# A fused two-block transformer kernel: linear attention's first decays and last head, the latent norms and the latent attention drains moved into neighbouring products, adaLN strips moved into the first feed-forward product, and the last output tile taken by halves

**Trace summary.** How to read it: one execution, slowest core, us unless ns; L and a number is a source line. 1 busy time by engine, 2 the same in 40 slices (tenths; PEclk the granted TensorE clock), 3 DMA queues, 4 the chain that set the end, 5 groups by cost and what they waited for, 6 DMA issues and landing times.

```text
span 2779.9 us, 36795 instructions
## 1 busy us (share of the span) xinstructions
PE 2688.7 (97%) x15334; PEld 2345.7 (84%) x15334; DVE 1743.1 (63%) x2079; ACT 1225.9 (44%) x1664; POOL 12.5 (0%) x24
## 2 busy tenths in 40 slices
PE   8989999999999999999999999999999999999998
PEld 6889877888978878888888888888998799899876
DVE  7866686767675577764445544456656656755764
ACT  6436444443444433444443343445343544544543
POOL 0000000000000000000000000000000000000000
PEclk9989999999999999999999999999999999999999
DMA  9987825888778347855555555555555555755233
GB/s 336 370 303 253 290 70 194 305 287 277 239 268 201 106 151 275 290 177 187 191 188 191 197 189 189 191 199 186 182 182 171 170 181 188 222 184 168 77 122 121
DMA packets 317033, 574.71 MB, mean 207 GB/s; under 512 B 22447, under 2 KB 61687, under 8 KB 315592
## 3 DMA queue, kind: packets, MB, share of 16 engines
q1 hardware_dynamic: 314034, 561.50, 60.5%
q0 software_dynamic: 2368, 10.77, 1.2%
q10 hardware_dynamic: 470, 0.16, 0.0%
HBM read 568.17 MB, written 4.21 MB: 206 GB/s over the span
## 4 chain that ended last, share of the span: by engine, by line
PE 85%; DVE 7%; DMA 3%; ACT 3%; issue 1%; SPq 0%; ACTq 0%; DVEq 0%
PE tile_ps L975 79%; PE misc_ps L975 5%; DVE w_lo L1988 2%; DMA w_raw<-in_w_mem_kv 2%; ACT w_hi L1503 1%; DMA w_raw<-in_w_in 1%; DVE probs_t L2079 1%; PE misc_ps L1307 1%; DVE strip_wide L2079 1%; PE misc_ps L1142 0%; DVE stats L2304 0%; PE misc_ps L1386 0%; DVE probs_t L2059 0%; ACT mem_t L1716 0%; DVE nsa_probs L2300 0%
## 5 line engine op out<-in xcount | busy, mean ns | idle before, releaser
L1988 DVE TENSOR_TENSOR w_lo<-w_raw,w_hi 128x1024 fp32r<-128x1024 f32 x866 | 1018.1, 1217 | 831.2 <-ACT w_hi L1503 828.7
L1503 ACT ACTIVATE w_hi<-w_raw 128x1024 fp32r<-128x1024 f32 x866 | 866.1, 1048 | 1203.1 <-PE tile_ps L975 1143.7
L975 PE MATMUL tile_ps<-w_hi,h_hi 128*128 128x512 f32 x1440 | 449.2, 393 | 7.9 <-DVE w_lo L1988 7.1
L975 PE MATMUL tile_ps<-w_hi,h_lo 128*128 128x512 f32 x1440 | 444.7, 390 | 0.0
L975 PE MATMUL tile_ps<-w_lo,h_hi 128*128 128x512 f32 x1440 | 444.5, 390 | 0.0
L975 PEld LDWEIGHTS tile_ps<-w_hi,h_hi 128*128 128x128 f32 x1440 | 268.6, 189 | 64.3 <-DVE w_lo L1988 8.8
L975 PEld LDWEIGHTS tile_ps<-w_lo,h_hi 128*128 128x128 f32 x1440 | 270.9, 188 | 56.9
L975 PEld LDWEIGHTS tile_ps<-w_hi,h_lo 128*128 128x128 f32 x1440 | 270.8, 188 | 56.7
L975 PE MATMUL tile_ps<-h_hi,w_hi 128*128 128x256 f32 x1776 | 298.1, 287 | 17.1 <-DVE h_lo L2363 8.9
L975 PE MATMUL tile_ps<-h_hi,w_lo 128*128 128x256 f32 x1776 | 294.7, 285 | 0.0
L975 PE MATMUL tile_ps<-h_lo,w_hi 128*128 128x256 f32 x1776 | 293.8, 285 | 0.0
(11 more groups left out here) (380 smaller groups left out, 2439.8 us busy)
## 6 DMA issues: line engine op xcount, KB each, us to landing
w_raw<-in_w_in SPq DMA_DIRECT2D x89, 1024.0 KB, 5.3
w_raw<-in_ffn_w_in SPq DMA_DIRECT2D x88, 1024.0 KB, 5.1
w_raw<-in_ada_w SPq DMA_DIRECT2D x80, 1024.0 KB, 5.1
w_raw<-in_w_out SPq DMA_DIRECT2D x48, 1024.0 KB, 5.1
w_raw<-in_ffn_w_down SPq DMA_DIRECT2D x44, 1024.0 KB, 5.1
w_raw<-in_b_w_in SPq DMA_DIRECT2D x33, 1024.0 KB, 5.2
w_raw<-in_a_w_in SPq DMA_DIRECT2D x32, 1024.0 KB, 5.6
w_raw<-in_w_kv SPq DMA_DIRECT2D x24, 1024.0 KB, 5.0
```

The lines of the kernel that those rows point to most:

```text
L975: return nc.tensor.matmul(o, l, r, start=start, stop=stop, skip_group_check=True)
L1503: f(w_hi[s_ % 2][:, hf], w_raw[r % 4][:, hf], ACT.Copy).then_inc(cut_hi, 1)
L1988: ins = v.tensor_tensor(w_lo[s_ % 2][:, hf], w_raw[r % 4][:, hf], f32(w_hi[s_ % 2][:, hf]), ALU.subtract)
```

**Timings so far.**

| what | value |
| --- | --- |
| median of 3 runs | 2782.33 us (2782.01 to 2783.64) |
| profiled execution | 2781.68 us, span 2779.9 us, granted clock 0.987 |
| PE busy | 2688.7 us, 97% of the span |
| DVE busy | 1743.1 us, 63% |
| ACT busy | 1225.9 us, 44% |
| chain that ended last | PE 85%, DVE 7%, DMA 3%, ACT 3% |

**Task.**

```python
h = rmsnorm(x, norm_mix_g) * (1 + scale_m) + shift_m     # the six mod rows: silu(c) @ ada_w + ada_b
p_q, p_k, p_v, p_g, p_gk, p_cq, p_ckv, p_kr, p_ga, p_gb = split(h @ w_in)
log_a = log_sigmoid(p_gk @ gla_gk_w + gla_gk_b) / 16
o = gla_chunked(q, k, v, log_a)                          # gated linear attention, 4 heads
y_gla = (rmsnorm(o, gla_onorm_g) * silu(p_g)) @ gla_wo
q_lat = rmsnorm(p_cq, mla_q_norm_g) @ mla_wuq            # latent of 512, 16 heads x (128 + 64 rotary)
kv = rmsnorm(p_ckv, mla_kv_norm_g) @ mla_wukv            # latent of 512
y_mla = mla_attention(q_nope, rope(q_rope), k_nope, rope(p_kr), v_m) @ mla_wo
x = x + gate_m * ((sigmoid(p_ga) * y_gla + sigmoid(p_gb) * y_mla) @ w_out)
h = rmsnorm(x, norm_ffn_g) * (1 + scale_f) + shift_f
x = x + gate_f * swiglu(h, ffn_w_in, ffn_w_down)
# second block: a pooling layer and a sparse-attention layer with memory attention, then
out = rmsnorm(x + concat(y_nsa, y_mem) @ w_out_2[1], final_g)
```

**Patch.** In linear attention, decays 0 and 1 move into the last tile of `gla_v`, and the last head's output into the first piece of `gla_g`. `mla_cq` and `mla_ckv` become mode "N"; their norms take sums of squares by rows on ACT out of PSUM, scale the rows while they are copied, and PE turns them to feature-major by eight transposes each inside the next products. The last four steps of each latent attention go into the next products (`mla_qn1` and `mla_qr1`, or `mla_wo`). The strips of `mla_ckv` and `w_out` go to `ffn_in0`; a strip's total is turned by four transposes and reduced by DVE, where PE multiplied it by a column of ones. The last tile of `w_out` and of `nsa_out` is computed in its last piece token half by token half, and the final norm, scaling and store follow per half. ACT and DVE get steps to match, most of them left out here.

```diff
-            Product("gla_k", 2, 4, rider=2), Product("gla_v", 4, 4, mode="N", rider=2),
+            Product("gla_k", 2, 4, rider=2), Product("gla_v", 4, 4, mode="N", rider=2, flat=True),
...
-            Product("mla_cq", 1, 4), Product("mla_ckv", 1, 4, rider=1),
+            Product("mla_cq", 1, 4, mode="N"), Product("mla_ckv", 1, 4, mode="N"),
...
-PRODUCTS += [Product("mla_wo", 4, 4, mode="N", rider=2, flat=True), Product("w_out", 4, 4, mode="N", rider=2)]
+PRODUCTS += [Product("mla_wo", 4, 4, mode="N", rider=2, flat=True), Product("w_out", 4, 4, mode="N", flat=True)]
 for _h, _n in enumerate(FFN_PARTS):
-    PRODUCTS += [Product(f"ffn_in{_h}", 2 * _n, 4, mode="N", flat=True), Product(f"ffn_down{_h}", 4, _n, mode="N")]
+    PRODUCTS += [Product(f"ffn_in{_h}", 2 * _n, 4, mode="N", flat=True, rider=0 if _h else 4), Product(f"ffn_down{_h}", 4, _n, mode="N")]
...
+        def drained(steps, hf):
+            for do in steps[:-4]:
+                do()
+            a, b, c, d = steps[-4:]
+            return [lambda: (a(), b()), lambda: (c(), d())] if hf else [a, b, lambda: (c(), d())]
         def in_groups(steps, sizes):
...
             for k in range(4):
-                sp.wait_ge(out_ready[k % 2], k // 2 + 1)
-                cs = slice(k // 2 * (D // 2), (k // 2 + 1) * (D // 2))
-                sp.dma_start(out[0, k % 2 * P:(k % 2 + 1) * P, cs], out_rows[:, k % 2, cs]).then_inc(st_out, 16)
+                tt, half = k // 2, k % 2
+                sp.wait_ge(out_ready[half], tt + 1)
+                cs = slice(half * (D // 2), (half + 1) * (D // 2))
+                sp.dma_start(out[0, tt * P:(tt + 1) * P, cs], out_rows[:, tt, cs]).then_inc(st_out, 16)
             sp.wait_ge(st_out, 64)
...
-                        for c in range(g.kc):
+                        by_halves = g.name in LAST_BY_HALVES and (tb, q) == g.order[-1]
+                        if by_halves:
+                            for k in range(q * g.kc, q * g.kc + g.kc):
+                                for s_, v_ in chunk_ready(k) if tb == 0 and chunk_ready else ():
+                                    pe.wait_ge(s_, v_)
+                            for tt in range(TT):
+                                for c in range(g.kc):
+                                    for a, (wi, xx) in enumerate(passes):
+                                        last = mm(ps[:, tt * 512:tt * 512 + g.width],
+                                                  xx(tb, q * g.kc + c)[:, tt * P:(tt + 1) * P], w[wi][:, c, 0:g.width], False,
+                                                  c == g.kc - 1 and a == len(passes) - 1)
+                                if tt == 0:
+                                    last.then_inc(half_done, 1)
+                        for c in range(0 if by_halves else g.kc):
                             k = q * g.kc + c
                             begin, end = k == 0, k == g.kp * g.kc - 1
...
-                pe.wait_ge(ada_done, 4 * (a - g.a0 + g.d0 + 1) + per(i, 4 * n))
+                d = a - g.a0 + g.d0
+                pe.wait_ge(ada_done, 4 * (d + 1) + per(i, 4 * n))
+                if d:
+                    pe.wait_ge(ada_read, d + per(i, n))
                 for b in range(BLK):
-                    last = mm(bank[3][:, bass.ds(per(i, BLK * n) + BLK * a + b, 1)],
-                              ada_acc[ada_buffer(g, a)][:, b * P:(b + 1) * P], ones[:, 0:1], True, True)
+                    last = nc.tensor.transpose(bank[3][:, b * P:(b + 1) * P], ada_acc[ada_buffer(g, a)][:, b * P:(b + 1) * P], ident)
                 last.then_inc(ada_sum, 1)
...
-            product("gla_v", *h)
...
+            product("gla_v", *h, between=placed({13: lambda: decays(0), 14: lambda: decays(1)}))
...
-            decays(0)
-            decays(1)
...
-            gla_output(GLA_H - 1)
...
             woven, last = in_next_tile([lambda hd=hd: turn_head(hd) for hd in range(GLA_H)], 0, 0)
-            product("gla_g", *h, between=woven)
+            pe.wait_ge(gl_red, 2 * GLA_H - 1)
+            product("gla_g", *h, between=[lambda: gla_output(GLA_H - 1)] + woven[1:])
             product("gate_a", *h, between=last, peel=True)
...
+            def turn_latent(name):
+                all_taken(pe, G[f"mla_{name}"])
+                if name == "ckv":
+                    pe.wait_ge(nm_lo, N["cq"].c0 + N["cq"].n)
+                turn_tile(latent[name], misc_ps[0]).then_inc(lat_turned, 1)
             product("mla_cq", *h)
-            product("mla_ckv", *h)
-            norm("cq")
+            product("mla_ckv", *h, between=placed({2: lambda: turn_latent("cq")}))
             product("mla_kr", *h)
-            norm("ckv")
-            product("gate_b", *h)
+            product("gate_b", *h, between=placed({1: lambda: turn_latent("ckv")}))
+            pe.wait_ge(nm_lo, N["ckv"].c0 + N["ckv"].n)
             all_taken(pe, G["mla_kr"])
...
-                product(f"mla_qn{hf}", *q_op, ready=done("cq"))
-                product(f"mla_qr{hf}", *q_op)
+                product(f"mla_qn{hf}", *q_op, ready=done("cq"), between=drain[0:2])
+                product(f"mla_qr{hf}", *q_op, between=drain[2:3])
                 turn = rotations(f"mla_q{hf}", cst("rot_mla"), [mla_qr[:, c, :] for c in range(BLK)], f"mla_qr{hf}")
                 product(f"mla_k{hf}", *kv_op, ready=done("ckv"), between=[lambda: (turn[0](), turn[1]()), lambda: (turn[2](), turn[3]())])
                 product(f"mla_v{hf}", *kv_op)
                 all_taken(pe, G[f"mla_k{hf}"])
                 pe.wait_ge(rp_done, ROPE0[f"mla_q{hf}"] + BLK)
-                attention(f"mla{hf}", f"mla_v{hf}")
+                drain = drained(attention_steps(f"mla{hf}", f"mla_v{hf}"), hf)
...
-            product("mla_wo", *o, ready=fin("mla1"), between=woven)
+            product("mla_wo", *o, chunk_ready=lambda k: fin(f"mla{k // HALF_H}") if k % HALF_H == 0 else [],
+                    between=drain + woven[2:])
...
+            def latent_rows(name):
+                n, dst = N[name], latent[name]
+                def take(i, tb, g, ps, tk):
+                    for tt in range(TT):
+                        act.wait_ge(nm_sq, n.a0 + tt)
+                        f(sq_out[:], ps[:, tt * NT:(tt + 1) * NT], ACT.Square, accum_out=row_var[:, tt:tt + 1]).then_inc(nm_sq, 1)
+                    act.wait_ge(nm_var, n.k + 1)
+                    f(row_rs[:, 0:TT], row_var[:, 0:TT], ACT.Sqrt).then_inc(nm_std, 1)
+                    act.wait_ge(lat_root, 1 + (name == "ckv"))
+                    act.wait_ge(piece_done, G["gla_wo"].p1)
+                    for tt in range(TT):
+                        last = f(dst[:, tt, :], ps[:, tt * NT:(tt + 1) * NT], ACT.Copy, scale=row_rs[:, tt:tt + 1])
+                    last.then_inc(tk, 1)
+                return take
...
+            ada_reads = [0]
+            def read_ada(d):
+                if d < ada_reads[0]:
+                    return
+                ada_reads[0] += 1
+                a = STRIP_TILES + d
+                dve.wait_ge(ada_sum, d + 1)
+                v.tensor_reduce(mod[:, BLK * a:BLK * a + BLK], in_chunks(bank[3]), AX.X, ALU.add).then_inc(ada_read, 1)
...
+                def halves_of_last(tb, g, ps, tk):
+                    cs, n, t = slice(tb * NT, (tb + 1) * NT), LAST_BY_HALVES[name], g.t0 + tb
+                    for tt in range(TT):
+                        half = ps[:, tt * NT:(tt + 1) * NT]
+                        if tt == 0:
+                            dve.wait_ge(half_done, n)
+                        else:
+                            tile_is_done(dve, g, 0, tb)
+                        if gated:
+                            ins = v.tensor_tensor(gated_sum[:, tt, :], half, gate_row[:, cs], ALU.mult)
+                            if tt == 0:
+                                own.wait(ins)
+                            else:
+                                ins.then_inc(tk, 1)
+                                dve.wait_ge(taken[t % 2], t // 2 + 1)
+                            ins = v.tensor_tensor(x[:, tt, cs], x[:, tt, cs], gated_sum[:, tt, :], ALU.add)
+                            if tt == 0:
+                                ins.then_inc(half_added, 1)
+                            else:
+                                ins.then_inc(row_added, 1)
+                                dve.wait_ge(row_added, sums_ + tb + 1)
+                        else:
+                            ins = v.tensor_tensor(x[:, tt, cs], x[:, tt, cs], half, ALU.add)
+                            if tt == 0:
+                                ins.then_inc(half_added, 1)
+                                dve.wait_ge(half_added, n)
+                            else:
+                                ins.then_inc(tk, 1)
+                                dve.wait_ge(taken[t % 2], t // 2 + 1)
+                            v.tensor_tensor(out_rows[:, tt, cs], x[:, tt, cs], final_row[:, cs], ALU.mult).then_inc(row_gained, 1)
+                            scale_out(tt)
```

(145 more changed lines are left out.)

33 lines of the change are left out of this document (8 added, 25 removed).

**After the run.**

| | before | after |
| --- | --- | --- |
| median | 2782.89 us of 4 runs (2782.01 to 2783.64) | 2735.22 us of 4 runs (2733.74 to 2737.34) |
| span of the profiled execution | 2779.9 us | 2735.6 us |
| PE busy | 2688.7 us | 2665.6 us |
| mean granted clock | 0.987 | 0.992 |

The profiled execution after is the slowest of its four, and its span is 44.3 us shorter; what follows is counted in the two traces. PE's busy time fell by 23.1 us, and its time without work by 44.3 - 23.1 = 21.2 us.

What follows compares the result with a forecast made beforehand. PE was taken to bound almost the whole kernel. Terms of 6 + 3 + 9 + 12 + 4.5 + 1.5 = 36 us saved led to a forecast of 2746 us, 8 times in 10 between 2737 and 2758.

Steps and rivals of the forecast that it cites:

- PE bounds the kernel: Almost the whole kernel: PE busy 97% of the span, 85% of the chain; the change pays where PE stands still between products.
- The first decays: Ahead of linear attention: PE idle for 6.5 us and a lowered clock after it; 6 us taken as saved.
- The last head: At the last head's output: PE idle for 3.1 us; 3 us taken as saved.
- The latent norms: From the start of mla_cq to the end of gate_b: 153.0 us would become 140.8, 12 us saved.
- The two drains: Ends of both latent attentions: about 5 us each with the clock's share, 9 us for both, the second being in lumps.
- The end: Output store: half leaves before PE ends, 3 us, and shorter scaling ahead of it, about 1.5 us; 4.5 us saved.
- Strip totals and strips: Strip totals by transpose and strips in ffn_in0: they move work that DVE hides there; 1 to 2 us saved.
- The other side: Woven steps behind weight cutting make PE wait longer inside products, its clock falling: about 2790 us; slower by over 0.2%: 0.03.

**Why the direction was right and the size too small.**

**What the gain is.** The kernel went from 2782.89 to 2735.22 us (47.7 us; 44.3 us between the two profiled spans), 1.8 us below the forecast's range of 2737 to 2758 us, because PE no longer stands still at the joins between products, and because the work behind each join no longer runs at a lowered clock. In the traces PE is idle for 21.2 us less, and the mean granted clock is 0.992 in place of 0.987. Undoing one part of the changed kernel at a time shows it: with the first decays between the products again it takes 2746.11 us (10.9 more), with both attention drains between them again 2745.19 us (10.0 more), with the two latents turned directly behind their own products 2752.02 us (16.8 more). These three are 37.7 us, though they needn't add up to the gain: the third arrangement is not that of before. A fourth part needs no wait: with a strip's total formed by a column of ones again it takes 2740.33 us (5.1 more).

**PE bounds the kernel, and a wait of PE is time gained one for one: right.** Besides the 21.2 us of idle time, PE's busy time fell by 23.1 us. Some 8 us of these are cheaper PE work (5.6 us for strip totals, 2.5 us for the latent products in mode N); much of the rest is the clock, as from the first latent attention to the third piece of mla_wo, where 1017 and 1018 matmul records take 172.4 us at a mean clock of 0.97 before and 166.7 us at 1.00 after. The DVE work that was moved (busy 1743.1 us before, 1745.6 after) did not come back as a limit except in one place, below.

**The first decays were put at 6 us: this step failed.** They gave 9.5 us in the trace, the largest miss of a single term. I named the lowered clock and then took less than the idle time alone, 6.5 us. The clock's price is measured: with dummy products in PE's waits, the kernel before took 2776.34 us in place of 2781.89, and the stretch with the decays got 1.8 us shorter with its wait as long as ever, since the scores behind it ran in 3.0 us in place of 4.8. The wait itself is long because ACT and DVE, in their fixed order, cut a weight piece ahead of the keys (0.96 and 2.36 us where the decays were put back between the products of the changed kernel).

The Trainium skill, "TensorE: Matmul & The Clock Gate", section "HAM oscillation — how this bites in real kernels", prices a lowered clock as the throttled time times (1 - 1.2/2.4), that is half of it. The trace agrees: in the first 26.4 us of the gate product behind the last head the mean clock was 0.94, so 0.06 x 26.4 / 0.5 = 3.2 us at half rate and 1.6 us lost by that rule; filling the wait took this stretch to 24.6 us, 1.8 us less.

**The last head was put at 3 us** and gave 4.2: 2.8 us of idle time, plus those 1.8 us of clock, less 0.6 us that the heads ahead of it took longer (48.4 us in place of 47.8). The idle time was right, and the clock behind it was left out of the term.

**The latent norms were put at 12 us** and gave 14.8, from the same mark to the same mark. The frame was right: mode N makes the two latent tiles 2.5 us cheaper, and what is left is PE alone. The 4 us that I allowed for transposes and strip totals were 2.6 (0.87 + 0.88 + 2 x 0.44), and the stretch to the last strip's total took 139.1 us where I had 140.8. The last 0.9 us are a reading that I had wrong: my 153.0 us ended with the last product, and the 1.33 us of ten small matmul records behind it are the last strip's total (eight records) and the first rotation (two), where after the change only the rotation's 0.43 us stand behind the stretch. What the runs add is where the gain sits. Turned between products but one product later, the two latents cost the stage 1.3 us; turned at once they cost it 16.4 us. So the distance between a product and the step that needs its result made the gain, and the place inside a product hardly any.

**The two drains were put at 9 us** and gave 10.3 us in the trace with the first pieces of the next product, and 7.9 (traces) to 10.0 us (medians) when undone alone. By the traces of that run half of it is idle time (4.0 us) and half is PE work at the lower clock (3.8 us). The worry about the second drain's two lumps was right in kind: 2.7 us of waiting are left there.

**The end was put at 4.5 us** and gave 3.7. Half of the output leaves earlier, and from PE's last product to the end of the span it is 7.4 us in place of 11.7. Of these 4.3 us, 0.6 are lost again in the long stretch ahead, and I can't assign them.

**Strip totals and strips were put at 1 to 2 us: the second step that failed.** I took them for work that other engines hide, but a strip's total is PE work: 0.79 us with ones and 0.44 us with transposes, 16 times, 5.1 us measured alone. Strips in the first feed-forward product were not free either. It takes 286.3 us in place of 283.2: three totals at 0.44 us are 1.3 us, and at its start PE waits 1.5 us for the low part of a weight piece, a wait that was not there before. The chain of the changed kernel shows what DVE does ahead of this piece:

```profile
1172.81 0.76 DVE probs_t L2128
1173.57 0.02 issue
1173.60 0.76 DVE probs_t L2128
1174.36 0.02 issue
1174.38 0.75 DVE probs_t L2128
1175.14 2.28 DVE w_lo L2046 x2
1177.42 0.14 issue
1177.55 2.52 PE tile_ps L985 x10
```

The first strip (`probs_t`) stands in DVE's order ahead of the cutting of a weight piece (`w_lo`), just behind the norm, where DVE had no slack. Against it stands w_out's stage, 4.6 us shorter. PE's waits of 1.1 us for low parts of weight pieces behind strips are gone there, one total fewer inside the product and two cheaper ones are 1.5 us, and 1.5 us are a term that I had put at nothing: the last tile of w_out by token halves, behind which the feed-forward product starts 6.9 us after PE's last matmul for w_out in place of 8.4. These shares, and the loss in the feed-forward product, were read from the traces and not tried by themselves.

**The other side did not happen.** The fear was that woven steps, behind weight cutting in the order of DVE and ACT, would make PE wait longer inside the products. They do wait in that order, but PE's waits for the low part of a weight piece came to 16.6 us in the whole kernel, 18.1 before, and in the latent stretch no wait is on the chain at all.

**What stays open.** By the traces the terms missed by 3.5 (first decays), 1.2 (last head), 2.8 (latents), 1.3 (drains), -0.8 (end) and 2.6 us (totals, strips and w_out's halves); the start took 2.2 us back, which leaves the 8 us between 36 and 44.3. The start is longer in a part that the change does not touch and that waits for weights; the medians, 47.7 us apart, and the spans, 44.3 us apart, differ for such reasons. Of the first stage's 9.5 us, 6.1 are idle time and 1.8 clock; 0.9 come from two cheaper totals and shorter runs of matmuls, and the rest I can't assign.

**What to carry to other kernels.**

Price a wait of PE as its idle time plus half of the time that PE then works at the lower clock, read from the granted clock of the stretch behind it; idle time inside the window costs nothing twice. To take such a wait away, move the step that needs the result one product later; whether it then stands inside the product or at its edge made 1.3 us of difference here, against 16.4 us for the distance. Count the small PE steps by their number: four float32 matmuls of one column cost 0.79 us, four transposes 0.44 us, and there were sixteen.

**What the runs showed that I had not expected.**

Useless work made the kernel faster: dummy products in four waits took the kernel before from 2781.89 to 2776.34 us (ratio 0.998, 0.997 to 0.9989), as these waits no longer lowered the clock. The kernel before already did the same at the norm ahead of the feed-forward product, with ten such matmul records. And runs of 192 matmuls between two strip totals took 43.65 us where the total was formed by ones and 43.55 us where it was transposed, with the same product around them; the traces don't say why.
